# One inference step of a hybrid decoder: the small work in the middle of a weight unit is put behind the unit, and the state space read-outs go in fours

### What is the reference?

```python
xn = rmsnorm(x, p['g_mix_norm'])
z = xn @ p['w_in']                        # 2048 -> 5120
q, k, v, u, h, gb, gc = jnp.split(z, SPLITS, axis=-1)
o_att = attend(q, k, v)                   # dilated windows; 8 sample batches read a cache of 2048 positions
y_ssm, h_re, h_im = ssm_mixer(u, p, ssm_h0)   # project by B, complex scan, read out by C, gelu, GLU
y_conv, conv_state = conv_mixer(h, gb, gc, p['conv_w'], conv_buf)
mixed = jnp.concatenate([rmsnorm(o_att, ...), rmsnorm(y_ssm, ...), rmsnorm(y_conv, ...)], axis=-1)
x = x + mixed @ p['w_out']                # 2048 -> 2048
xn = rmsnorm(x, p['g_ffn_norm'])
x = x + (silu(xn @ p['w_gate']) * (xn @ p['w_up'])) @ p['w_down']   # 2048 -> 5632 -> 2048
```

### Which lines change?

From slot 23 (SCAN0 - 1) on, `middle(s)` runs after the whole unit, just ahead of `end(s)`. Read-outs are done for four state tiles at a time instead of two, in four column tiles of the array, with two more buffers (`hb_third`, `hb_more`) for the states; the scan's last part waits only for the read-out four tiles back. To make room, the sample's new values `vn` are kept in half the width on all 128 partitions, and turned and weighed in two halves of 64 rows. On VectorE the prompt's norms of a slot come ahead of the evictions; the sum of squares of the convolution is a slot earlier, and its scales are split over two slots. Context is cut to a line around each change.

```diff
@@ -93,7 +93,7 @@
 PROMPT0 = 66
-SUM_SSM, SUM_CONV = 76, 84
+SUM_SSM, SUM_CONV = 76, 83
 ATT0 = PROMPT0 + 18
@@ -201,6 +201,7 @@
         rstd = keep.take("rstd", [P, NT])
+        hb_third = at("hb_third", [P, 2, NT], F32, keep.pos)
         rtmp = keep.take("rtmp", [P, NT])
@@ -255,12 +256,13 @@
         kv = upper.take("kv", [P, KV, ATT_WIDTH])
+        hb_more = upper.take("hb_more", [P, 2, NT])
         sall = upper.take("sall", [P, NKEYS])
         mask_new = upper.take("mask_new", [P, (2 * DEC_BATCH - 1) * DEC_SEQ])
-        vn = upper.take("vn", [P, ATT_WIDTH])
+        vn = upper.take("vn", [P, ATT_WIDTH // 2])
         osb = upper.take("osb", [P, 2 * P])
@@ -271,9 +273,10 @@
-        early = Region(ZEND, ZEND + KV * 4 * ATT_WIDTH)
+        early = Region(ZEND, ZEND + KV * 4 * ATT_WIDTH + 2 * 4 * NT)
         sq_first = early.take("sq_first", [P, KT, NT])
         btmp = early.take("btmp", [P, 4, ST, 32])
+        hbs = [hb, hb_odd, hb_third, hb_more]
         params = Region(early.end, early.end + 4 * NKEYS)
@@ -374,7 +377,7 @@
             for i in range(ST):
-                if scan_slot(i, 4) + 2 == s and i % 4 == 1:
+                if scan_slot(i, 4) + 2 == s and i % 4 == 3:
                     middle.append((5, ("y", i // 4)))
@@ -405,7 +408,7 @@
             if s == VN_SLOT:
-                end += [(6, ("vn", 0)), (7, ("vn", 1))]
+                end.append((7, ("vn", 0)))
             for b in range(LATE):
@@ -616,10 +619,11 @@
                 bank, w = (7 if g else 6), (4 if g < 2 else 2)
-                act.activation(ptk[:, 4 * g:4 * g + w, :].rearrange("p a n -> p (a n)"), ps[:, bank, 0:w * P], ACT.Copy) \
-                    .then_inc(S["pt_moved"], 1)
-                if g == 2:
-                    act.activation(ptk_late[b][0:64, :] if b < LATE else ptk[0:64, KEY_TILES, :], ps[0:64, bank, 256:384], ACT.Copy).then_inc(S["pt_moved"], 1)
+                new = g == 2 and b >= LATE
+                act.activation(ptk[:, 4 * g:4 * g + w + new, :].rearrange("p a n -> p (a n)"), ps[:, bank, 0:(w + new) * P], ACT.Copy) \
+                    .then_inc(S["pt_moved"], 1 + new)
+                if g == 2 and b < LATE:
+                    act.activation(ptk_late[b][:], ps[:, bank, 256:384], ACT.Copy).then_inc(S["pt_moved"], 1)
@@ -734,9 +738,8 @@
                 if s == VN_SLOT:
-                    for c in range(2):
-                        act.wait_ge(S["vn_done"], c + 1)
-                        act.activation(vn[0:64, 512 * c:512 * c + 512], ps[0:64, 6 + c, :], ACT.Copy).then_inc(S["vn_moved"], 1)
+                    act.wait_ge(S["vn_done"], 1)
+                    act.activation(vn[:], ps[:, 7, :], ACT.Copy).then_inc(S["vn_moved"], 1)
                 for b in range(LATE):
@@ -955,9 +958,9 @@
                 if part == 4:
-                    if i >= 2:
-                        dve.wait_ge(S["c_done"], i // 2 * 2)
-                    h = hb_odd if i % 2 else hb
+                    if i >= 4:
+                        dve.wait_ge(S["c_done"], i // 4 * 4)
+                    h = hbs[i % 4]
                     step(v.tensor_tensor(h[:, 0], tm[:, 0], tm[:, 3], ALU.subtract), wait=False)
@@ -1026,6 +1029,8 @@
                     gained_low(V_MIX, 0, s + 3, 2)
+                for r in prompt_pair(s, 1):
+                    prompt_norms(r)
                 if is_last(s) and s >= 2 * U_IN - 1:
@@ -1035,8 +1040,6 @@
                     variance(5, NC, 3)
-                for r in prompt_pair(s, 1):
-                    prompt_norms(r)
                 for it in range(NC):
@@ -1084,8 +1087,9 @@
                 if s == SUM_CONV:
-                    scales(2)
+                    scales_first(2)
                 if s == SUM_CONV + 1:
+                    scales_rest(2, rstd)
                     normed(ZH, V_OUT, rstd)
@@ -1522,16 +1526,15 @@
                 pe.wait_ge(S["ssm_h"], i + 1)
-                if i == 1:
+                if i == 3:
                     pe.wait_ge(S["c_ready"], 1)
-                if i % 4 == 1:
-                    fill(5, "y", i // 4)
+                fill(5, "y", i // 4)
                 for plane in range(2):
-                    for j, h in ((i - 1, hb), (i, hb_odd)):
+                    for j, h in zip(range(i - 3, i + 1), hbs):
                         q = slice(32 * (j % 4), 32 * (j % 4) + 32)
                                          tile_position=(0, 32 * (j % 4)))
-                last.then_inc(S["c_done"], 2)
+                last.then_inc(S["c_done"], 4)
@@ -1563,7 +1566,10 @@
                 if g == 2:
-                    last = t_.transpose(ps[0:64, bank, 256:384], sall[:, KEY_TILES * P:NKEYS], ident[:])
+
+                    for e in range(2):
+                        last = t_.matmul(ps[64 * e:64 * e + 64, bank, 256:384], sall[:, KEY_TILES * P:NKEYS], ident[:], start=True, stop=True,
+                                         tile_position=(0, 64 * e))
                 last.then_inc(S["pt_done"], 1)
@@ -1572,14 +1578,21 @@
+            def weigh_new(bank, turned, start, stop):
+                for c in range(4):
+                    q = slice(64 * (c // 2), 64 * (c // 2) + 64)
+                    last = t_.matmul(ps[32 * c:32 * c + 32, bank, 0:2 * P], turned[q, 32 * c:32 * c + 32], vn[q, 2 * P * (c % 2):2 * P * (c % 2) + 2 * P],
+                                     start=start, stop=stop, tile_position=(64 * (c // 2), 32 * c))
+                return last
+
             def values(b, j):
                 if j == KEY_TILES - 1 and b >= LATE:
-                    pe.wait_ge(S["vn_moved"], 2)
-                    weigh(4, ptk[0:64, KEY_TILES, :], vn[0:64, :], False, False)
+                    pe.wait_ge(S["vn_moved"], 1)
+                    weigh_new(4, ptk[:, KEY_TILES, :], False, False)
                 n = KV_AT["v", b, j, 0]
@@ -1639,7 +1652,7 @@
-                for i in range(1, ST, 2):
+                for i in range(3, ST, 4):
                     if scan_slot(i, 4) + 2 == s:
@@ -1692,17 +1705,18 @@
                     pe.wait_ge(S["z_done"], 28)
-                    for c in range(2):
-                        fill(6 + c, "vn", c)
-                        for i in range(4):
-                            last = t_.transpose(ps[0:64, 6 + c, P * i:P * i + P], z[:, ZV + 4 * c + i, SEQ:NT], ident[:])
-                        last.then_inc(S["vn_done"], 1)
+                    fill(7, "vn", 0)
+                    for i in range(4):
+                        for e in range(2):
+                            last = t_.matmul(ps[64 * e:64 * e + 64, 7, P * i:P * i + P], z[:, ZV + 4 * e + i, SEQ:NT], ident[:], start=True, stop=True,
+                                             tile_position=(0, 64 * e))
+                    last.then_inc(S["vn_done"], 1)
                 for b in range(LATE):
                         fill(7, "late", b)
-                        pe.wait_ge(S["vn_moved"], 2)
+                        pe.wait_ge(S["vn_moved"], 1)
                         pe.wait_ge(S["pt_moved"], 4 * b + 4)
-                        weigh(7, ptk_late[b][0:64, :], vn[0:64, :], True, True).then_inc(S["late_done"], 1)
+                        weigh_new(7, ptk_late[b], True, True).then_inc(S["late_done"], 1)
                     if s == LATE_SLOTS[b] + 1:
@@ -1741,8 +1755,10 @@
                         last.then_inc(S["bank_done"], 1)
-                    if n == 1:
+                    if n == 1 and u < SCAN0 - 1:
                         middle(u)
+                if u >= SCAN0 - 1:
+                    middle(u)
                 end(u)
```

### What did one profiled run look like?

One profiled execution on the slowest core, in us unless ns is written; L12 is line 12 of the kernel. 1 busy time (PEld: TensorE's weight loads), 2 busy tenths in 40 slices (PEclk: granted clock), 3 DMA queues, 4 the chain that ended last, 5 costly groups with the idle time before them and its releaser, 6 DMA issues.

```text
span 1535.0 us, 27068 instructions
## 1 busy us (share of the span) xinstructions
PE 1504.5 (98%) x11072; PEld 1417.8 (92%) x11072; DVE 824.9 (54%) x1068; ACT 572.1 (37%) x751; POOL 264.6 (17%) x371
## 2 busy tenths in 40 slices
PE   9999999999999999999999999999999999999997
PEld 9998776667777899999999999999999999999997
DVE  6669987774366667544444444444444433333434
ACT  6323333325554344333333333333333433333332
POOL 7886655420350000000000000000000000000100
PEclk9999999999999999999999999999999999999998
DMA  7546799999689344444444444444444444444442
GB/s 265 186 163 202 286 361 347 367 347 347 246 301 347 126 151 151 147 146 149 148 150 150 150 150 150 149 148 146 147 148 150 151 151 151 152 144 154 143 152 108
DMA packets 82850, 296.59 MB, mean 193 GB/s; under 512 B 9936, under 2 KB 10832, under 8 KB 82384
## 3 DMA queue, kind: packets, MB, share of 16 engines
q1 hardware_dynamic: 82768, 295.43, 56.4%
HBM read 289.31 MB, written 5.43 MB: 192 GB/s over the span
## 4 chain that ended last, share of the span: by engine, by line
PE 85%; DVE 6%; issue 5%; DMA 2%; ACT 1%; POOL 1%; POOLq 0%; ACTq 0%; DVEq 0%
PE ps L1842 19%; PE ps L1841 19%; PE ps L1843 19%; PE ps L1737 6%; PE ps L1739 6%; PE ps L1738 6%; DMA kv<-in_cv 2%; PE ps L1545 2%; PE ps L1571 2%; DVE wlo L892 1%; PE ps L1794 1%; PE ps L1793 1%; PE ps L1792 1%; PE ps L1637 1%; PE ps L1532 1%
## 5 line engine op out<-in xcount | busy, mean ns | idle before, releaser
L1164 DVE TENSOR_TENSOR wlo<-raw,whi 128x1024 fp32r<-128x1024 f32 x264 | 325.2, 1232 | 520.0 <-ACT whi L774 519.9
L774 ACT ACTIVATE whi<-raw 128x1024 fp32r<-128x1024 f32 x264 | 279.9, 1060 | 606.2 <-PE ps L1843 601.7
L1843 PE MATMUL ps<-xh,wlo 128*128 128x320 f32 x1400 | 432.6, 309 | 0.0
L1841 PE MATMUL ps<-xh,whi 128*128 128x320 f32 x1400 | 432.6, 309 | 0.0
L1842 PE MATMUL ps<-xl,whi 128*128 128x320 f32 x1400 | 432.6, 309 | 0.0
L1843 PEld LDWEIGHTS ps<-xh,wlo 128*128 128x128 f32 x1400 | 262.8, 188 | 0.0
L1841 PEld LDWEIGHTS ps<-xh,whi 128*128 128x128 f32 x1400 | 262.8, 188 | 0.0
L1842 PEld LDWEIGHTS ps<-xl,whi 128*128 128x128 f32 x1400 | 262.8, 188 | 0.0
L1737 PE MATMUL ps<-xh,whi 128*128 128x320 f32 x760 | 245.6, 323 | 7.1 <-issue 3.5
L1739 PE MATMUL ps<-xh,wlo 128*128 128x320 f32 x760 | 235.5, 310 | 0.0
L1738 PE MATMUL ps<-xl,whi 128*128 128x320 f32 x760 | 235.3, 310 | 0.0
(11 more groups left out here) (308 smaller groups left out, 1499.8 us busy)
## 6 DMA issues: line engine op xcount, KB each, us to landing
raw<-in_w_gu SPq DMA_DIRECT2D x176, 512.0 KB, 3.5
raw<-in_w_dn SPq DMA_DIRECT2D x88, 512.0 KB, 3.5
raw<-in_w_in SPq DMA_DIRECT2D x80, 512.0 KB, 5.2
kv<-in_ck SPq DMA_DIRECT2D x80, 512.0 KB, 6.9
kv<-in_cv SPq DMA_DIRECT2D x80, 512.0 KB, 7.3
raw<-in_w_out SPq DMA_DIRECT2D x32, 512.0 KB, 3.6
x<-in_xt SPq DMA_DIRECT2D x8, 320.0 KB, 8.1
out_kv<-z SPq DMA_DIRECT2D x2, 1280.0 KB, 9.1
```

The costliest lines, as they stand in the source:

```text
L774: act.activation(whi[:, j % SPL, :], raw[:, j % RAW, :], ACT.Copy).then_inc(S["w_hi"], 1)
L1164: v.tensor_tensor(wlo[:, j % SPL, :], raw[:, j % RAW, :], whi[:, j % SPL, :].bitcast(F32), ALU.subtract) \
L1841: t_.matmul(out, whi[:, slot, w], ah[:, k, :], start=(k == 0), stop=False)
L1843: last = t_.matmul(out, wlo[:, slot, w], ah[:, k, :], start=False, stop=(k == 2 * units - 1))
```

### How long did it take before?

| | before |
|---|---|
| time, median of 3 (lowest to highest) | 1533.78 us (1533.09 to 1535.32) |
| time of the profiled execution / its span | 1536.85 us / 1535.0 us |
| TensorE busy | 1504.5 us (98%) |
| VectorE / ScalarE / GpSimd busy | 824.9 / 572.1 / 264.6 us |
| 175 to 335 us (scan and sample attention): TensorE, VectorE busy | 150.78, 132.02 of 160 us |
| the same stretch: DMA share, rate | 0.91, 340 GB/s |
| 335 to 445 us (prompt attention, GLU): TensorE busy | 108.50 of 110 us |

### Faster or slower?

The edit hardly moved the run time (+0.40%).

The changed kernel takes 1541.04 us (median of 5, 1539.23 to 1542.97) where the kernel before takes 1533.78 us: a ratio of 1.0040, with a 95% interval of 1.0029 to 1.0051. It is slower, by about 6 us. The quotient of the two medians, 1.0047 or 7.3 us, lies inside that interval.

A forecast was written before the change was run, and what follows sets the result against it. TensorE was taken to set the pace in the changed slots, weight and cache transfers close behind. 19 us lost, 8 gained and 5 absorbed were put down as about 5 us slower: 1538 us, range 1527 to 1548.

The forecast's parts named there:

- Copies exposed: Behind twelve projections, scores or turns needing banks 6 and 7 wait for ScalarE's copy: about 0.9 us each, 11 us lost.
- Masks exposed: In eight slots, prompt scores expose two masks of bank 6, about 0.8 us with hand-over: 6 us lost.
- GLU and the shorter way to the prompt's turns: In the prompt's part, these may add 2 us to the loss.
- Absorbed by slack: Later demand should absorb 4 to 6 us of the waits for cache values and for the copy.
- Excursions saved: Inside weight units, about 25 slots lose one entry and exit, estimated at 0.2 us: some 5 us gained.
- Read-outs in fours: Four of eight read-out visits vanish, each about a projection's size, 0.73 us: some 3 us gained.
- The way to a faster kernel: Slots from 175 to 335 us paced by transfers and VectorE, exposed copies free: 1528 us; chance of faster 0.25.

### Why was the prediction right, and which terms were off?

The prediction was 1538 us, 1527 to 1548, slower the likeliest. The time of 1541.04 us lies in the range, and the direction held. The terms of its sum, 19 us lost, 8 us gained and 5 us absorbed, make 6 us and not the 5 us that it put down, so by its own terms it should have said 1540 us.

The main cause is the move of the small work behind the weight unit. The small work is the projections, the prompt scores and the like that used to run in the middle of a weight unit. Half a unit of weight products used to stand between such a piece and the next user of its PSUM banks; without it TensorE waits until ScalarE or VectorE has emptied the bank. With the small work put back inside the unit and all other edits kept, the kernel took 1530.47 us, a ratio to before of 0.9963 instead of 1.0040: about 12 us. With the move alone on the kernel before, the ratio was 1.0064: 9.8 us slower. In both kernels with the move, TensorE waits 15 us for the projection's copy and the prompt's masks; with the small work inside it waits 3.3 us.

Step by step:

- **Copies exposed, foreseen as twelve times 0.9 us, 11 us.** The trace has ten waits, 9.5 us in all, and an eleventh of 0.85 us under another name. The size held, and for most of it the reason too: eight waits of 0.80 to 0.85 us are the lost cover, 6.5 us. The other three, 3.8 us, the prediction did not have: ScalarE copies into `xs`, and VectorE still reads that buffer for the state tile before. Two of these three were there before, with 2.4 us.
- **Masks exposed, foreseen as 0.8 us in eight slots, 6 us.** The trace has six waits, 5.8 us in all, none of it there before. The step held.
- **GLU and the shorter way to the prompt's turns, foreseen as 2 us.** No wait for GLU appears. The waits ahead of the prompt's turns rose from 2.7 us (1.9 and 0.8) to 3.7 us (2.6 and 1.1). The term was too big by half. With prompt scores, GLU and sums put back inside the unit the kernel gained about 8.6 us on the changed one, and with projections and read-outs put back about 5.5 us, so the prompt's half is the dearer one. The masks and these waits account for 6.8 us of the 8.6 us, and the excursions saved there go against it; the rest stays open.
- **Absorbed by slack, foreseen as 4 to 6 us.** The wait for cache values fell by 2.6 us (5.3 to 2.7 us), and the 2.4 us of old waits for the copy are part of the new ones: 5.0 us. The size held.
- **Excursions saved (an excursion is a break in a weight unit for a piece of small work), foreseen as 0.2 us times 25, 5 us.** Mis-sized. The busy time of the first of the three weight products, which is longer after a break, is 245.0 us with the small work inside and 241.6 us behind the unit, all else equal: 3.4 us, or 0.14 us for each of 25. TensorE's whole busy time differs by 2.8 us (1500.9 and 1498.1 us). On the kernel before, the move alone took that product from 245.6 to 242.4 us. By the lengths of the slots less their waits, the saving is 2.3 us: 0.1 to 0.2 us in 18 of 27 slots, and nothing in the four with GLU.
- **Read-outs in fours, foreseen as 3 us for four visits saved.** Mis-sized the other way. Three slots from which a visit and nothing else vanished (32, 53 and 62) became shorter by 1.40, 1.38 and 1.38 us, 4.2 us together. The fourth visit stood in slot 43 beside a projection whose copy VectorE holds up: with the small work inside the unit TensorE then waits 0.88 us for that copy, in the changed kernel 1.07 us, and the slot is only 0.25 us shorter in both. So four visits gave about 4.4 us. The estimate took a projection's 0.73 us; a read-out is longer. TensorE's timeline of the kernel before, one read-out of two tiles:

```profile
314.32 0.46 PE L1532 MATMUL ps<-hb,cmat 128*32 128x320 f32 x1
314.33 0.46 PE L1532 MATMUL ps<-hb_odd,cmat 128*32 128x320 f32 x1
...
315.15 0.43 PE L1532 MATMUL ps<-hb,cmat 128*32 128x320 f32 x1
```

and of the changed kernel, one of four tiles:

```profile
220.21 0.46 PE L1535 MATMUL ps<-hb,cmat 128*32 128x320 f32 x1
220.22 0.46 PE L1535 MATMUL ps<-hb_odd,cmat 128*32 128x320 f32 x1
220.22 0.46 PE L1535 MATMUL ps<-hb_third,cmat 128*32 128x320 f32 x1
220.23 0.46 PE L1535 MATMUL ps<-hb_more,cmat 128*32 128x320 f32 x1
...
221.04 0.43 PE L1535 MATMUL ps<-hb,cmat 128*32 128x320 f32 x1
```

Both take four steps, 0.27 to 0.29 us apart, of which the first and the last are shown. Two tiles or four run side by side in a step, so a visit that goes saves its four steps and its way in and out. That several small products run at once in different tiles of the array is what the Trainium skill says (page "TensorE: Matmul & The Clock Gate", section "Part 3: Packing small matmuls — row/col tiling"); this trace agrees, with starts 0.01 us apart.

- **Two terms left out: the sample's new values.** Their turn waited 1.7 us for a mask in bank 6 before. The change uses bank 7 alone, and that wait is gone from the trace. Against this, a sample's last turn, which is now done in two halves of 64 rows, takes longer: with the small work inside the unit, seven slots that hold one (42, 48, 54, 60, 66, 72 and 78) are 0.24 to 0.27 us longer than before, 1.8 us in all.

That the forecast came so close is partly luck. The two mis-sized terms pull in opposite directions and nearly cancel (1.6 to 2.7 us less, 1.4 us more), and so do the two that were left out. The way to a faster kernel that the prediction named, that transfers and VectorE would hide the exposed copies, did not come about: with projections and read-outs put back inside the unit the kernel gained about 5.5 us. VectorE did set the time of a copy, but in three slots only, and there TensorE waited for it.

What stays open is the exact share of the halves. By the starts of the slots in the traces, the move costs 3.1 us up to slot 66 (1.95 us gained instead of 5.08) and 6.2 us from there to slot 84 (7.9 us lost instead of 1.7), against 5.5 and 8.6 us by the ratios; each trace is one execution, and each ratio has an interval of about 1.7 us to either side, so a difference of two is known to about 2.4 us.

### What carries over to other kernels?

The long uniform stream is a cover: in this kernel small work cut into it costs 0.1 to 0.2 us for the way in and out, while the same work put beside the next user of its banks costs 0.8 to 1.1 us for each hand-over through ScalarE or VectorE. Before pieces are merged, list for each PSUM bank who fills it next, how long its reader takes, and what that reader itself waits for: three of the copies started late because VectorE still read the buffer they write. And a wait that is hidden by reordering can come back under another name: with the value products put ahead of the scores the waits for copy and masks fell by 8.7 us and the time stayed at 1.0041 of before, since keys and the next user of the bank were then waited for.

### What did the runs show that was not expected?

The granted clock of TensorE dropped in the trace of the kernel before, just behind the longest wait of that stretch. The weight unit that starts at 490.31 us had waited 2.67 us:

```profile
490.31 0.38 PE L1737 MATMUL ps<-xh,whi 128*128 128x320 f32 x1 [2.67 <-issue]
```

Two windows of that stretch (start and end, length, busy time of PE, PEld, DVE, ACT and POOL, then the granted clock, DMA share, GB/s):

```profile
488.00:492.00 4.00, 1.69 (x9) 1.73 (x10) 3.90 (x9) 0.29 (x1) 0.00 (x0) 0.91 0.95 377
492.00:496.00 4.00, 4.00 (x28) 3.64 (x31) 2.77 (x6) 0.32 (x1) 0.00 (x0) 0.66 0.45 150
```

In the four microseconds before and behind these two the clock is 1.00. A mean of 0.66 is a mix of the level of 1.2 GHz and that of 2.4 GHz. Thirteen weight products of that unit started 0.25 to 0.27 us apart instead of 0.15 us, which is 1.5 us. The changed kernel waits 1.21 us at the same place and keeps a clock of 1.00.

The drop is not this one execution's alone. The kernel with the move and nothing else waits 2.11 us there, and its clock falls too, to a mean of 0.57 from 498 to 502 us. In the six kernels that wait 1.21 to 1.66 us at this place it stays at 1.00. Elsewhere it fell behind a shorter wait as well: with the value products put first it was 0.50 from 264 to 266 us, behind a wait of 1.21 us.

So the 3.6 us by which the changed kernel's trace catches up there are about 1.5 us of clock, 1.5 us of a shorter wait (2.67 to 1.21 us) and 0.6 us from slot 84, which no longer holds the sum of squares. Which edit shortens the wait was not separated: putting the sum back makes it 1.66 us, so the sum is at most a part. With one trace for each kernel, it is open how often the clock falls there.
